# A transformer block's first stage reordered, and block products of a two-way scan evicted by two engines

### Which function is being tuned?

```python
mod_l = jax.nn.silu(c) @ w_ada[layer] + b_ada[layer]
mod_c = jax.nn.silu(c_ctx) @ w_ada[layer] + b_ada[layer]
...
hl = _modulate(_rmsnorm(x, norm1_g[layer]), sh1, sc1)
hc = _modulate(_rmsnorm(h_ctx, norm1_g[layer]), csh1, csc1)
...
ya_c, ya_l = _two_way(_rwkv7_scan, _rwkv7_scan, rc[0], rc[1], rl[0], rl[1],
                      jnp.zeros((bsz, RWKV_H, RWKV_HS, RWKV_HS), F32), need_ctx)
```

### Which lines change?

First stage: context and latent tokens are loaded before the modulation weights. ScalarE makes the norm's sums ahead of all copies of modulation rows. From the fourth tile on, TensorE transposes two feature blocks after each tile; VectorE (latent) and ScalarE (context) copy them to `hT` unmodulated, and after the columns are there VectorE modulates five blocks in place and ScalarE three. The bias `b_ada` is added to the columns by VectorE, with no matmul of its own, and each column matmul is cut into two halves of 64 columns.

Scan: VectorE evicts products 1, 3, 5, 7 and 9 (the second direction), ScalarE the even ones and 10 to 13. Each direction has its own semaphore, and the second direction's output matmuls are issued in two halves around `lv_b`.

```diff
@@ -303,10 +305,9 @@
         sp.wait_ge(k.sem("cleared"), 1)
         sp.dma_start(k.const, k.ins["const_tables"]).then_inc(k.sem("const_in"), 16)
         self.load_rows(sp, 0)
-        sp.dma_start(self.bada[0:1, :], k.ins["b_ada"][:, 0:2 * D]).then_inc(k.sem("rows_in"), 16)
-        weights_sync(k, sp, 0, RSLOT)
         sp.dma_start(self.X[:, 0:CCH, :], k.ins["ctx"][0].rearrange("(t p) d -> p t d", p=P)).then_inc(k.sem("x_in"), 16)
         sp.dma_start(self.X[:, CCH:NCH, :], k.ins["x"][0].rearrange("(t p) d -> p t d", p=P)).then_inc(k.sem("x_in"), 16)
+        weights_sync(k, sp, 0, RSLOT)
...
         for n in range(NADA):
             self.ada(pe, n)
+            if n >= NADA // 2 - 1:
+                self.turn(pe, 2 * (n - NADA // 2 + 1))
+                self.turn(pe, 2 * (n - NADA // 2 + 1) + 1)
 
         pe.wait_ge(k.sem("tile_free"), 8)
         for j in range(16):
-            ins = pe.matmul(k.bank[7][:, 2 * j:2 * j + 2], self.mod[:, j * P:(j + 1) * P], k.c("sel2"),
-                            start=True, stop=True)
+            for q in (slice(0, HS), slice(HS, P)):
+                ins = pe.matmul(k.bank[1][q, 2 * j:2 * j + 2], self.mod[:, j * P:(j + 1) * P][:, q], k.c("sel2"),
+                                start=True, stop=True)
         ins.then_inc(k.sem("modc_done"), 1)
 
-        pe.wait_ge(k.sem("x_scaled"), NCH)
-        for d in range(KT):
-            if d >= 2:
-                pe.wait_ge(k.sem("h_ready"), 2 * (d - 1))
-            lat, ctx = k.bank[4 + d % 2], k.bank[6 + d % 2]
-            if d == 1:
-                pe.wait_ge(k.sem("modc_ready"), 1)
-            for t in range(CCH):
-                pe.transpose(ctx[:, t * P:(t + 1) * P], self.X[:, t, d * P:(d + 1) * P], k.c("ident"))
-            for t in range(LCH):
-                ins = pe.transpose(lat[:, t * P:(t + 1) * P], self.X[:, CCH + t, d * P:(d + 1) * P], k.c("ident"))
-            ins.then_inc(k.sem("turned"), 1)
+    def turn(self, pe, d):
+        k = self.k
+        if d >= KT:
+            return
+        if d == 0:
+            pe.wait_ge(k.sem("x_scaled"), NCH)
+        if d >= 2:
+            pe.wait_ge(k.sem("lat_copied"), d - 1)
+            pe.wait_ge(k.sem("ctx_copied"), d - 1)
+        lat, ctx = k.bank[4 + d % 2], k.bank[6 + d % 2]
+        for t in range(CCH):
+            pe.transpose(ctx[:, t * P:(t + 1) * P], self.X[:, t, d * P:(d + 1) * P], k.c("ident"))
+        for t in range(LCH):
+            ins = pe.transpose(lat[:, t * P:(t + 1) * P], self.X[:, CCH + t, d * P:(d + 1) * P], k.c("ident"))
+        ins.then_inc(k.sem("turned"), 1)
 
     def ada(self, pe, n):
         k = self.k
         k.await_weights(pe, "ada%d" % n)
         if n >= 2:
             pe.wait_ge(k.sem("tile_free"), n - 1)
-        w = k.slot("ada%d" % n)
-        bank = k.bank[2 * (n % 2)]
-        ada_columns(k, pe, bank, w, True)
-        pe.matmul(bank[0:32, 0:GW], k.c("ones")[0:1, 0:32], self.bada[0:1, n * GW:(n + 1) * GW],
-                  start=False, stop=True).then_inc(k.sem("tile_done"), 1)
+        ada_columns(k, pe, k.bank[2 * (n % 2)], k.slot("ada%d" % n)).then_inc(k.sem("tile_done"), 1)
...
-        self.mod_rows(act, 0, NADA // 2)
...
-        self.mod_rows(act, NADA // 2, NADA)
+        for n in range(NADA):
+            self.mod_rows(act, n, n + 1)
+            if n >= NADA // 2 - 1:
+                for d in (2 * (n - NADA // 2 + 1), 2 * (n - NADA // 2 + 1) + 1):
+                    if d < KT:
+                        act.wait_ge(k.sem("turned"), TURNED["x"] + d + 1)
+                        act.activation(k.hT[:, d, 0:CTX], k.bank[6 + d % 2][:, 0:CTX], ACT.Copy).then_inc(k.sem("ctx_copied"), 1)
+        act.wait_ge(k.sem("modA_ready"), 1)
+        act.wait_ge(k.sem("lat_copied"), KT)
+        act.wait_ge(k.sem("ctx_copied"), KT)
+        for d in range(HDVE, KT):
+            for x, q in ((slice(0, CTX), 1), (slice(CTX, TOK), 0)):
+                act.activation(k.hT[:, d, x], k.hT[:, d, x], ACT.Identity, bias=k.modc[:, d, q:q + 1],
+                               scale=k.modA[:, d, q:q + 1]).then_inc(k.sem("h_ready"), 1)
...
+        for d in range(KT):
+            dve.wait_ge(k.sem("turned"), TURNED["x"] + d + 1)
+            dve.tensor_copy(k.hT[:, d, CTX:TOK], k.bank[4 + d % 2]).then_inc(k.sem("lat_copied"), 1)
         dve.wait_ge(k.sem("cols_ready"), 1)
         dve.wait_ge(k.sem("modc_done"), 1)
-        dve.tensor_copy(k.modc, k.bank[7][:, 0:32].rearrange("p (a b) -> p a b", a=16)).then_inc(k.sem("modc_ready"), 1)
+        dve.tensor_tensor(k.modc, k.bank[1][:, 0:32].rearrange("p (a b) -> p a b", a=16),
+                          bc(k.col("b_ada", 0, 16).unsqueeze(2), [P, 16, 2]), ALU.add).then_inc(k.sem("modc_ready"), 1)
         dve.wait_ge(k.sem("modc_ready"), 1)
         link(dve.tensor_scalar(k.modA, k.modc[:, 8:16, :], 1.0, None, ALU.add))
-        link(dve.tensor_tensor(k.modA, k.modA, bc(k.col("norm1_g", 0, 8).unsqueeze(2), [P, 8, 2]), ALU.mult))
-        for d in range(KT):
-            dve.wait_ge(k.sem("turned"), TURNED["x"] + d + 1)
-            dve.tensor_scalar(k.hT[:, d, 0:CTX], k.bank[6 + d % 2][:, 0:CTX], k.modA[:, d, 1:2], k.modc[:, d, 1:2],
-                              ALU.mult, ALU.add).then_inc(k.sem("h_ready"), 1)
-            dve.tensor_scalar(k.hT[:, d, CTX:TOK], k.bank[4 + d % 2], k.modA[:, d, 0:1], k.modc[:, d, 0:1],
-                              ALU.mult, ALU.add).then_inc(k.sem("h_ready"), 1)
+        dve.tensor_tensor(k.modA, k.modA, bc(k.col("norm1_g", 0, 8).unsqueeze(2), [P, 8, 2]), ALU.mult)\
+            .then_inc(k.sem("modA_ready"), 1)
+        dve.wait_ge(k.sem("modA_ready"), 1)
+        dve.wait_ge(k.sem("lat_copied"), KT)
+        dve.wait_ge(k.sem("ctx_copied"), KT)
+        for d in range(HDVE):
+            for x, q in ((slice(0, CTX), 1), (slice(CTX, TOK), 0)):
+                dve.tensor_scalar(k.hT[:, d, x], k.hT[:, d, x], k.modA[:, d, q:q + 1], k.modc[:, d, q:q + 1],
+                                  ALU.mult, ALU.add).then_inc(k.sem("h_ready"), 1)
...
+    def lv_kept(self, pe, it, n):
+
+        for d in range(2):
+            pe.wait_ge(self.k.sem("lv_kept%d" % d), LV // 2 * it + n)
...
         if lat:
-            self.outputs(pe, 0, g, i)
+            self.outputs(pe, 0, g, i, range(HT))
         if more:
             self.lv_a(pe, it + 1)
         if lat:
-            self.outputs(pe, 1, g, i)
+            self.outputs(pe, 1, g, i, (0,))
         if more:
             self.lv_b(pe, it + 1)
+        if lat:
+            self.outputs(pe, 1, g, i, (1,))
...
-            self.keep_lv(act, first, 0, 12)
+            self.lv_scalar(act, first, (0, 2, 4, 6, 8, 10, 11))
...
-    def keep_lv(self, act, it, lo, hi):
+    def keep_lv(self, copy, eng, it, which):
 
         k = self.k
         four = lambda x: x.rearrange("p (h x) -> p h x", h=GH)
-        for n in range(lo, hi):
-            act.wait_ge(k.sem("lv_done"), LV * it + n + 1)
+        for n in which:
+            d = n % 2
+            lo, hi = self.lohi(d)
+            eng.wait_ge(k.sem("lv_done"), LV * it + n + 1)
             if n < 4:
-                p, d = n // 2, n % 2
-                s, e = self.se(p, d)
-                ins = act.activation(self.T1[e, d], four(k.bank[4 + n][e, 0:128]), ACT.Copy, scale=-1.0)
+                s, e = self.se(n // 2, d)
+                ins = copy(self.T1[e, d], four(k.bank[4 + n][e, 0:128]), -1.0)
             elif n < 8:
-                p, d = n // 2 - 2, n % 2
-                s, e = self.se(p, d)
-                ins = act.activation(self.XT[s, d, :, e], four(k.bank[n][s, 128:256]), ACT.Copy)
+                s, e = self.se(n // 2 - 2, d)
+                ins = copy(self.XT[s, d, :, e], four(k.bank[n][s, 128:256]), 1.0)
             elif n < 10:
-                d = n - 8
                 s, e = self.se(d, d)
                 o = s.start % HS
-                ins = act.activation(self.XB[e, d, :, o:o + BS], four(k.bank[4 + 3 * d][e, 256:384]), ACT.Copy)
+                ins = copy(self.XB[e, d, :, o:o + BS], four(k.bank[4 + 3 * d][e, 256:384]), 1.0)
             elif n < 12:
-                d = n - 10
-                lo_, hi_ = self.lohi(d)
-                ins = act.activation(self.XB[hi_, d], four(k.bank[4 + d][hi_, 0:256]), ACT.Copy, scale=-1.0)
+                ins = copy(self.XB[hi, d], four(k.bank[4 + d][hi, 0:256]), -1.0)
             else:
-                d = n - 12
-                lo_, hi_ = self.lohi(d)
-                ins = act.activation(self.XT[lo_, d, :, hi_], four(k.bank[4 + d][lo_, 256:512]), ACT.Copy)
-            ins.then_inc(k.sem("lv_kept"), 1)
+                ins = copy(self.XT[lo, d, :, hi], four(k.bank[4 + d][lo, 256:512]), 1.0)
+            ins.then_inc(k.sem("lv_kept%d" % d), 1)
+
+    def lv_scalar(self, act, it, which):
+        self.keep_lv(lambda dst, src, x: act.activation(dst, src, ACT.Copy, scale=x), act, it, which)
+
+    def lv_vector(self, dve, it, which):
```

(53 more changed lines are left out.)

### Where does the old version spend its time?

One profiled execution on the slowest core, in us unless ns is written; L12 is line 12 of the kernel. 1 busy time (PEld: TensorE's weight loads), 2 busy tenths in 40 slices (PEclk: granted clock), 3 DMA queues, 4 the chain that ended last, 5 costly groups with the idle time before them and its releaser, 6 DMA issues.

```text
span 1958.0 us, 22956 instructions
## 1 busy us (share of the span) xinstructions
PE 1583.8 (81%) x9515; PEld 814.5 (42%) x9515; DVE 801.1 (41%) x1271; ACT 368.2 (19%) x689; POOL 213.5 (11%) x345
## 2 busy tenths in 40 slices
PE   5996885898876787999959997997587777877872
PEld 2553434754343663544645433466222222222220
DVE  1426692424676354697563354345311111111113
ACT  2003413312222331011554210001000000000001
POOL 0000102200011111595000002000000000000001
PEclk9998997998988898999989998998698998989897
DMA  9113248003124001223102127544399999999995
GB/s 325 62 44 92 92 160 272 3 28 108 54 81 136 2 13 54 65 70 117 50 22 100 48 81 252 168 153 182 149 427 429 428 427 429 428 429 426 430 429 196
DMA packets 148800, 365.17 MB, mean 186 GB/s; under 512 B 5531, under 2 KB 118525, under 8 KB 135277
## 3 DMA queue, kind: packets, MB, share of 16 engines
q1 hardware_dynamic: 135680, 320.26, 43.3%
q0 software_dynamic: 5648, 26.30, 3.6%
q10 hardware_dynamic: 7390, 17.43, 2.3%
HBM read 329.88 MB, written 34.10 MB: 186 GB/s over the span
## 4 chain that ended last, share of the span: by engine, by line
PE 60%; DMA 18%; DVE 9%; issue 6%; ACT 5%; SPq 1%; POOL 0%; POOLq 0%; ACTq 0%; DVEq 0%
PE bank L448 23%; DMA arena<-in_e_w 14%; PE bank L2330 8%; PE bank L2007 5%; PE bank L447 3%; PE bank L2024 3%; PE bank L776 2%; DMA mod_rows<-arena 2%; DVE arena L1231 1%; PE bank L2344 1%; DMA arena<-in_w_ada 1%; PE bank L808 1%; PE bank L1499 1%; PE bank L900 1%; PE bank L431 1%
## 5 line engine op out<-in xcount | busy, mean ns | idle before, releaser
L448 PE MATMUL bank<-arena 128*128 128x512 f32 x1136 | 520.3, 600 | 20.2 <-issue 15.2
L2330 PE MATMUL bank<-arena 128*64 128x512 f32 x1088 | 269.6, 654 | 75.7 <-DMA arena<-in_e_w 46.5
L448 PEld LDWEIGHTS bank<-arena 128*128 128x128 f32 x1136 | 218.0, 193 | 242.8 <-issue 236.2
L2330 PEld LDWEIGHTS bank<-arena 128*64 128x64 f32 x1088 | 83.2, 150 | 251.3 <-issue 190.5
L2384 DVE TENSOR_TENSOR arena<-arena,bank 128x512 f32<-128x512 f32 x17 | 17.5, 1027 | 320.3 <-PE bank L2330 320.3
L2344 PE MATMUL bank<-arena 128*64 128x512 f32 x544 | 123.9, 609 | 14.1 <-DVE arena L2387 14.1
L2007 PE MATMUL bank<-arena 128*128 128x512 f32 x256 | 116.5, 617 | 12.1 <-DVE arena L2111 7.6
L1231 DVE TENSOR_TENSOR arena<-bank,arena 128x256 f32<-128x256 f32 (+1 forms) x128 | 53.5, 482 | 124.5 <-PE bank L776 124.1
L1777 DVE SCALAR_TENSOR_TENSOR arena<-arena 128x512 f32<-128x512 f32 x90 | 102.8, 1142 | 3.2
L2355 ACT ACT_TABLE_LOAD x17 | 21.8, 1283 | 392.9 <-DVE arena L2392 368.4
L2007 PEld LDWEIGHTS bank<-arena 128*128 128x128 f32 x256 | 50.5, 198 | 77.6 <-issue 72.2
(11 more groups left out here) (410 smaller groups left out, 1909.6 us busy)
## 6 DMA issues: line engine op xcount, KB each, us to landing
arena<-in_e_w SPq DMA_DIRECT2D x102, 2048.0 KB, 18.5
arena<-in_w_ada SPq DMA_DIRECT2D x24, 1024.0 KB, 6.0
arena<-in_w_in SPq DMA_DIRECT2D x21, 1024.0 KB, 5.6
arena<-in_w_in SPq DMA_DIRECT2D x33, 512.0 KB, 5.2
expert_rows<-arena SPq DMA_DIRECT2D x1, 12288.0 KB, 42.0
expert_rows<-arena ACTq DMA_DIRECT2D x17, 512.0 KB, 11.4
gate_tiles<-arena ACTq DMA_DIRECT2D x32, 256.0 KB, 2.0
arena<-gate_tiles SPq DMA_DIRECT2D x8, 1024.0 KB, 8.1
```

Of the source, the lines that this page charges most:

```text
L448: last = pe.matmul(lat[:, 0:LAT], lhs, k.hT[:, kt, CTX:TOK], start=(kt == 0), stop=(kt == KT - 1))
L2330: ins = pe.matmul(bank[2 + w][half(u), :], self.xT[:, kt, half(u)], k.we[name][u][:, kt, :], start=(kt == 0), stop=(kt == KT - 1))
```

### What were the times without the change?

| what | us |
|---|---|
| median of three runs | 1961.02 (1955.45 to 1963.51) |
| profiled execution | 1960.2, span 1958.0 |
| TensorE busy | 1583.8 (81%) |
| VectorE busy | 801.1 (41%) |
| ScalarE busy | 368.2 (19%) |

### Did it help?

Faster: a run takes 1.2% less time than it did.

The changed kernel takes 1935.36 us (median of four runs, 1934.17 to 1938.64) against 1959.9 us for the kernel before (median of four, 1955.45 to 1963.51): a ratio of 0.9878, 95% interval 0.9862 to 0.9894. It is 24.5 us faster; 17.5 us were forecast, and the time lies 0.64 us under the range's low end.

A forecast was written before the change was run, and what follows sets the result against it. The prediction took the chain of waits through the first stage and the scan's twelve chunk steps as the bound. It summed 4.5 + 13 = 17.5 us saved, so 1961 becomes 1944 us, range 1936 to 1955.

The forecast's parts named there:

- The scan's sum, 13 us: Twelve chunk steps of the two-way scan: 8.7 us from context steps and starts plus 4.5 us from latent steps, together 13 us.
- 1.45 us off each of four context steps and two starts: Scan: halving ScalarE's evictions between two engines saves 0.58 + 0.87 = 1.45 us each time, 8.7 us in all.
- 0.75 us off each of six latent steps: Scan: output matmuls cover part and VectorE has other work first, so transposes start some 0.75 us earlier, 4.5 us in all.
- The first stage's 4.5 us: First stage: the last modulated block is written at about 59 us instead of 63.44, 4.5 us saved.
- four pairs of transposes at 2.8 us and four tiles at 1.93 us in series: First stage, TensorE: tokens scaled near 31 us, then transposes between the modulation tiles, all ending near 51 us.
- The column turn, about 3 us forecast: First stage, behind the last modulation tile: in 64-wide halves the turn takes about 3 us instead of 6.99.
- The split scaling: First stage, after the columns: the split scaling of the tokens takes 3.5 us, ending at about 59 us.
- That all of it would reach the end: Whole kernel: the stage's 4.5 us and the scan's 13 us all lie on the chain, so 17.5 us come off.
- lost clock only as a reason for a wider range: Behind the first stage: TensorE's projections may keep less granted clock, which widens the range; no size given.

### Why was the prediction right in direction and too small?

**The main cause.** The change took 24.5 us off, from 1959.9 to 1935.36 us, where 17.5 us were forecast (1944 us, range 1936 to 1955). By the medians the larger part is the scan. With the scan's changes alone the kernel took 1943.69 us against 1960.39 (0.9912, interval 0.9877 to 0.9946), and with VectorE's evictions given back to ScalarE in that kernel the two loops went from 195.8 to 207.9 us, of 209.2 in the kernel before. TensorE waits there for the evictions of small block products before it can transpose the next operands into the same banks; two engines that evict one direction each shorten the wait from 4.14 us to between 2.85 and 3.02 us in context steps and from 4.19 to 3.62 us in latent ones. The other part is the first stage: with it alone the kernel took 1950.13 us (0.9939, 0.9919 to 0.9958). The two intervals overlap, so their order is less sure than that each of them is a gain. The two ratios multiply to 0.9852, near the measured 0.9878 within their intervals.

**The scan's sum, 13 us: nearly right, for partly other reasons.** The forecast took 1.45 us off each of four context steps and two starts and 0.75 us off each of six latent steps. The loops lost 14.4 us. The terms by waits were put too high: 1.45 us in a context step measured 1.1 to 1.3, at a start 1.1, and 0.75 in a latent step measured 0.57. An eviction of 32x128 by VectorE takes 0.289 us (median) where ScalarE's takes 0.268 to 0.272, and TensorE starts 0.14 us after the last one instead of 0.04. That 0.1 us comes with the two semaphores that TensorE now waits for, since it is also 0.14 where ScalarE evicts everything and both are kept. The Trainium skill, "VectorE: DVE Perf Modes", Specifications, says that ScalarE sits closer to PSUM and VectorE closer to SBUF; the two medians agree with the direction. By the measured waits the loops lose about 4 x 1.2 + 6 x 0.57 + 2 x 1.1 (the starts) = 10.4 us.

What was not foreseen is the clock, and it acted both ways. From a first block product to the next, the last interval of each loop took 19.15 us before, with a granted clock of 0.57 over 4 us of it, where the one ahead of it took 17.6. After the change both take 17.0 us, at 1.00. That gives 2 x 1.5 = 3 us more. The same part of that interval, before and after (columns: stretch, length, busy time of TensorE, its weight loads, VectorE, ScalarE and GpSimd, granted clock, DMA):

```profile
698.00:702.00 4.00, 4.00 (x62) 3.76 (x62) 0.00 (x0) 2.02 (x5) 1.15 (x4) 0.57 0.02 4
```

```profile
681.00:685.00 4.00, 3.04 (x74) 2.80 (x72) 0.00 (x0) 2.59 (x7) 1.15 (x4) 1.00 0.01 4
```

These 3 us are not shown to come from the shared evictions. The same interval took 17.5 us in both loops where ScalarE evicted everything but the output matmuls were split, and 17.6 us in the second loop of the kernel with the new first stage and the old scan, whose first loop again had 19.1. In the context steps it went the other way: one wait of the first loop fell from 4.14 to 2.85 us, but the whole interval to the next step's first block product only from 19.39 to 18.93. In both kernels that wait lies in a stretch of some 7 us at a granted clock of 0.50 or 0.51; TensorE worked for 4.98 us of it before and for 6.01 after. What it had waited there, it now works at half clock.

**The first stage's 4.5 us: the failed step, 13.2 us measured.** The prediction put four pairs of transposes at 2.8 us and four tiles at 1.93 us in series and had them end near 51 us. They ended at 42.9, and those 8.1 us are nearly all of the 8.7 by which the stage was put too low. The step that failed is the size of the two terms, read from a stretch in which TensorE ran at 1.2 GHz between waits for weights, and with it the path: in series on TensorE they outlast the landings (1.93 + 2.6 = 4.5 us a round at half clock, 2.6 being what the first pair still took), while a landing comes every 3 us. Once transposes followed the fourth tile without a gap, the clock rose to 2.4 GHz at about 34 us; a tile took 1.07 us instead of 1.94 and a pair of blocks 1.4, so that a round took 2.5 us and fitted between two landings. So the transposes cost nothing behind the last tile, and its weights (41.84 us) again set the end. With the transposes put behind the tiles, the last tile took 1.93 us, the projections began 8.1 us later (58.4 instead of 50.3 us) and the kernel was 8.3 us slower. The Trainium skill, "TensorE: Matmul & The Clock Gate", What's actually happening, calls the slow state the default one, which activity releases; the same 16 matmuls of a tile, 1.94 us long from 29.84 us on and 1.07 us long from 34.30 us on, agree.

**Quick tiles alone did not do it.** Spare matmuls in the old first stage made the tiles as quick (1.07 us), but the projections began only 1.8 us earlier (61.7 instead of 63.5 us) and the time stayed (0.9996, 0.9976 to 1.0015). The quick tiles waited for their weights, and the column turn, the small matmuls that make columns of the modulation rows, fell back to half clock; what a quick turn would have brought there was not measured. It is the work moved into the waits that counts; the clock made it fit.

**The column turn, about 3 us forecast, 2.06 measured.** The step was right and its size a little high. The old 6.99 us were two things, by one run with the 128-wide column matmuls put back: a whole one took 0.113 us at full clock and 0.213 at half, and two 64-wide halves 0.062 at full. Why two halves take less than one whole was not tested. The split scaling, forecast at 3.5 us, took 4.0.

**That all of it would reach the end: wrong in part.** The prediction added the stage's gain to the scan's without loss, and named lost clock only as a reason for a wider range. From the first projection to the first loop the same code took 242.6 us instead of 236.4, at a mean granted clock of 0.89 instead of 0.92:

```profile
63.50:299.90 236.40, 199.29 (x1039) 102.08 (x1040) 131.11 (x200) 52.58 (x86) 12.70 (x30) 0.92 0.32 101
```

```profile
50.30:292.90 242.60, 204.82 (x1040) 103.81 (x1042) 131.11 (x200) 52.43 (x86) 12.68 (x30) 0.89 0.32 99
```

VectorE, ScalarE and GpSimd have the same busy time in both within 0.2 us, TensorE 5.5 us more. Some 2.1 us of this come right at the start: TensorE now idles 4.8 us while the blocks are modulated, and its first two pairs of projection matmuls take 4.97 us instead of 2.85 (0.70 + 0.86 + 1.29), at a granted clock of 0.50:

```profile
47.80:54.60 6.80, 4.35 (x7) 2.50 (x8) 6.18 (x12) 2.11 (x4) 3.78 (x7) 0.50 0.64 196
```

So the stage's 13.2 us were 7.0 at the first loop, 1.1 more were lost between the loops, and 3.4 us came back behind them in unchanged code. The last two are within what one execution differs from another: the stretch behind the second loop took 1236.2 us in the profiled execution of the kernel before, 1230.2 with the scan's changes alone and 1231.9 with ScalarE evicting everything, all with the same code there. The loss ahead of the first loop is more than that: with the new first stage alone that stretch took 240.5 us, again longer than the 236.4 before. The forecast gained too little in the stage (8.7 us short) and lost nothing behind it (some 4 us too good, all unchanged stretches together). That the errors partly cancelled is why the time is only just out of the range, and that is luck.

**What stays open.** Why unchanged stretches fall into half-clock phases at some starts and not at others was not settled; no run changed it by itself. In one execution the stage ended 3.9 us later (column matmuls whole, 54.2 us) and the first loop began only 0.4 us later.

### What carries over to other kernels?

Durations of TensorE read from a stretch where it waits between short bursts can be those of its lower clock: here a tile took 1.93 us between waits and 1.07 us once the waits were filled. If a change fills the waits, add up the sum with both values, and ask with each whether the added work still fits between the landings; keeping TensorE busy without moving work brought nothing. Where TensorE waits for a string of small evictions, count them on the chain and divide them among engines that are idle just then. A gain at the front is worth its measured size only if the clock behind it stays the same: compare the granted clock and busy time of the unchanged stretch, in more than one execution where the difference is a few microseconds.

### What did the runs show of the hardware that was not expected?

- The clock can fall while TensorE never waits. In the run with 128-wide column matmuls it was at 1.00 until past 44.9 us and at 0.50 from 45.5 on, in a row of back-to-back matmuls that lasted from 43.66 to 49.4 us. With spare matmuls in the old stage the same happened at the head of the same row (6.64 us long, 0.53 granted on average). With 64-wide halves the row was over after 2.06 us, ahead of the fall.
- The granted clock in the profile can read 1.00 in the opening of a run where durations say otherwise. In the kernel after it gives 1.00 both for 30 to 34 us and for 34.2 to 42 us, though the tile took 1.94 us before 34 us and 1.07 after:

```profile
30.00:34.00 4.00, 4.00 (x27) 2.73 (x24) 1.35 (x3) 0.77 (x2) 0.00 (x0) 1.00 1.10 348
34.20:42.00 7.80, 7.72 (x90) 5.28 (x92) 4.24 (x7) 3.66 (x10) 0.00 (x0) 1.00 1.10 349
```

In an opening stretch the duration of a repeated matmul is the better clock.
